# Two heads at a time on halves of TensorE's array, and probabilities divided before they are transposed

**Profiler page.** The page is one execution under the profiler, slowest core; times in us unless marked ns, Lnnn a source line. Parts: engine busy times, 40 slices in busy tenths (PEclk is TensorE's granted clock), DMA queues, the critical chain, the costliest instruction groups (busy, mean ns, idle before and its releaser), DMA issues.

```text
span 2226.2 us, 26268 instructions
## 1 busy us (share of the span) xinstructions
PE 2159.1 (97%) x10012; PEld 1786.9 (80%) x10012; DVE 1620.5 (73%) x1698; ACT 977.3 (44%) x1281; POOL 9.4 (0%) x21
## 2 busy tenths in 40 slices
PE   4799999999999999999999999999999999999998
PEld 3578888878888888888887888878888888888886
DVE  6999898987789988777668666587665545455546
ACT  4354444454444344434445444464444344434444
POOL 0000000000000000000000000000000000000000
PEclk9899999999999999999999999999999999999999
DMA  9978788958889999987755533348765555555543
GB/s 397 421 315 315 301 317 358 360 237 362 336 324 374 377 380 376 361 305 288 273 225 209 185 128 119 140 174 324 282 248 204 194 187 192 188 198 191 189 151 151
DMA packets 82559, 593.06 MB, mean 266 GB/s; under 512 B 9424, under 2 KB 9584, under 8 KB 10912
## 3 DMA queue, kind: packets, MB, share of 16 engines
q1 hardware_dynamic: 81216, 587.31, 68.6%
q0 software_dynamic: 1248, 4.44, 0.6%
HBM read 589.62 MB, written 2.10 MB: 266 GB/s over the span
## 4 chain that ended last, share of the span: by engine, by line
PE 86%; DVE 8%; DMA 3%; ACT 2%; DVEq 1%; issue 0%; SPq 0%; ACTq 0%
PE ps L1381 26%; PE ps L1383 26%; PE ps L1382 26%; PE ps L1369 3%; DVE w_lo L819 2%; DMA ada_raw<-in_ada 2%; DVE ada_raw L823 2%; PE ps L1476 1%; DMA raw<-in_ab_in 1%; PE ps L1409 1%; PE ps L1411 1%; PE ps L1410 1%; PE ps L1475 1%; PE ps L1494 0%; PE ps L1493 0%
## 5 line engine op out<-in xcount | busy, mean ns | idle before, releaser
L819 DVE TENSOR_TENSOR w_lo<-raw,w_hi 128x1024 fp32r<-128x1024 f32 x728 | 880.9, 1222 | 460.5 <-ACT w_hi L485 455.9
L485 ACT ACTIVATE w_hi<-raw 128x1024 fp32r<-128x1024 f32 x728 | 763.8, 1060 | 970.0 <-PE ps L1383 794.6
L1381 PE MATMUL ps<-w_hi,xT_hi 128*128 128x512 f32 x1940 | 769.2, 396 | 26.2 <-DVE xT_lo L1083 23.5
L1383 PE MATMUL ps<-w_hi,xT_lo 128*128 128x512 f32 x1940 | 760.3, 392 | 0.0
L1382 PE MATMUL ps<-w_lo,xT_hi 128*128 128x512 f32 x1940 | 759.8, 392 | 0.0
L1381 PEld LDWEIGHTS ps<-w_hi,xT_hi 128*128 128x128 f32 x1940 | 367.2, 189 | 106.2 <-DVE xT_lo L1083 25.8
L1383 PEld LDWEIGHTS ps<-w_hi,xT_lo 128*128 128x128 f32 x1940 | 366.9, 189 | 78.2
L1382 PEld LDWEIGHTS ps<-w_lo,xT_hi 128*128 128x128 f32 x1940 | 367.5, 189 | 74.2
L823 DVE SCALAR_TENSOR_TENSOR ada_raw<-ada_raw,cond 128x2048 f32<-128x2048 f32 x176 | 401.8, 2283 | 11.1 <-DMA ada_raw<-in_ada 9.7
L1381 PE MATMUL ps<-w_hi,hT_hi 128*128 128x512 f32 x896 | 351.6, 392 | 1.1 <-DVE work L1276 1.1
L1383 PE MATMUL ps<-w_hi,hT_lo 128*128 128x512 f32 x896 | 349.0, 390 | 0.0
(11 more groups left out here) (182 smaller groups left out, 955.3 us busy)
## 6 DMA issues: line engine op xcount, KB each, us to landing
ada_raw<-in_ada SPq DMA_DIRECT2D x176, 1024.0 KB, 6.7
raw<-in_ffn_in SPq DMA_DIRECT2D x176, 1024.0 KB, 4.9
raw<-in_ffn_out SPq DMA_DIRECT2D x88, 1024.0 KB, 4.9
raw<-in_ab_in SPq DMA_DIRECT2D x48, 1024.0 KB, 9.0
raw<-in_swa_in SPq DMA_DIRECT2D x20, 1024.0 KB, 5.2
raw<-in_ab_out SPq DMA_DIRECT2D x16, 1024.0 KB, 7.4
raw<-in_swa_out SPq DMA_DIRECT2D x16, 1024.0 KB, 4.8
spare<-in_ada SPq DMA_DIRECT2D x8, 1024.0 KB, 9.0
```

Source lines behind the costliest of these rows:

```text
L485: nc.scalar.activation(w_hi[:, p % PAIRS, :, :], raw[:, t % RAW, 2 * (p % 2):2 * (p % 2) + 2, :], ACT.Copy).then_inc(hi_ready, 1)
L819: tt(w_lo[:, p % PAIRS, :, :], raw[:, (p // 2) % RAW, 2 * (p % 2):2 * (p % 2) + 2, :], w_hi[:, p % PAIRS, :, :].bitcast(F32), ALU.subtract ...
L1381: mm(out, hi[:, kt, tok], w_hi[:, q % PAIRS, k, :], start=(kt == 2 * ps0), stop=False)
L1383: last = mm(out, lo[:, kt, tok], w_hi[:, q % PAIRS, k, :], start=False, stop=(kt == 2 * ps1 - 1))
```

**Timings so far.**

- time, median of 3 (lowest, highest): 2228.31 us (2227.92, 2229.03)
- span of the profiled execution: 2226.2 us
- TensorE matmuls busy, share of the span: 2159.1 us, 97%
- VectorE / ScalarE busy, share: 73% / 44%
- the attention of the second layer, from the first mask matmul of L1478 to the last: 1269.3 to 1401.1 us
- TensorE busy from 1300 to 1340 us, granted clock: 40.00 of 40.00 us, 1.00
- VectorE busy / ScalarE busy in the same 40 us: 25.69 us / 19.68 us
- VectorE, `w_lo` of 1024 elements per partition (L819): 1222 ns
- VectorE, one operation on 256 elements per partition (L1047): 416 ns
- ScalarE, `w_hi` (L485): 1060 ns

**Reference program.**

```python
mask = (rel >= 0) & (rel < C_WINDOW) & (k_pos[None, :] >= 0)
s = jnp.einsum('bkgqd,bksd->bkgqs', qi, kw).astype(jnp.float32) * scale
s = jnp.where(mask, s, -jnp.inf)
sink = jnp.broadcast_to(sink_logits, s.shape[:-1] + (1,))
p = jax.nn.softmax(jnp.concatenate([s, sink], axis=-1), axis=-1)[..., :-1]
return jnp.einsum('bkgqs,bksd->bkgqd', p.astype(v.dtype), vw)
...
return merge_heads(y) @ w_out + b_out
```

**Modification.** Scores: the masks of two heads go in with one wide matmul, and the two heads of a pair are computed from partitions 0 to 63 and 64 to 127, so that the keys need no zero-padded second copy. Outputs: values are the stationary operand and the transposed probabilities stream past them, two heads into the two column halves, so the result comes out transposed already. The division moves ahead of the transposes, onto the probabilities. Steps move in the tables; six of the eight units (`w` not in `C_BEHIND`) have all four transposes ahead of pair `c_base(w) + 4`.

```diff
-C_PE = {0: "scores", 3: "pT01", 4: "pT23", 6: "out", 7: "yT"}
-C_ACT = {4: "exps", 7: "copy0", 8: "copy2", 11: "hi"}
-C_DVE = {4: "tops", 6: "recip", 7: "copy1", 8: "copy3", 9: "y", 11: "lo"}
+C_PE = {0: "scores", 3: "pT01", 4: "pT23", 6: "out"}
+C_ACT = {4: "exps", 7: "copy0", 8: "copy2", 10: "hi"}
+C_DVE = {4: "tops", 6: "scale", 7: "copy1", 8: "copy3", 10: "lo"}
+C_BEHIND = (1, 3)
...
+            def scale_probs(u, pr):
+
+                recip(u, c=True)
+                heads = pr.rearrange("p (e i) n -> p e i n", e=2)
+                by = rden[:, 0, :, :].rearrange("p t (e i) -> p t e i", e=2)
+                for i in range(2):
+                    for t in range(TT):
+                        w = heads[:, :, i, 128 * t:128 + 256 * t]
+                        last = tt(w, w, by[:, t, :, i].unsqueeze(2).broadcast_to([P, 2, 128 + 128 * t]), ALU.mult)
+                    last.then_inc(probs_scaled, 1)
...
-            nc.vector.memset(work[:, 0:2048], 0.0)
...
+            def c_scores(half, c):
+
+                for e in range(2):
+                    mm(bank(4 + e).rearrange("p (i n) -> p i n", i=2), ident_b[:, :],
+                       mask_c[:, :, :].rearrange("p a s -> p (a s)").unsqueeze(1).broadcast_to([P, 2, SEQ]), start=True, stop=False)
+                    mm(bank(6 + e)[:, 0:2 * P].rearrange("p (i n) -> p i n", i=2), ident_b[:, :],
+                       mask_own.unsqueeze(1).broadcast_to([P, 2, P]), start=True, stop=False)
+                for i in range(2):
+                    for e in range(2):
+                        r = slice(64 * e, 64 * e + 64)
+                        mm(bank(6 + e)[:, i * P:(i + 1) * P], qT[r, 2 * half + i, 0:P], kT_c[r, c, 0:P],
+                           start=False, stop=i == 1)
+                    for e in range(2):
+                        r = slice(64 * e, 64 * e + 64)
+                        last = mm(bank(4 + e)[:, i * SEQ:(i + 1) * SEQ], qT[r, 2 * half + i, P:SEQ], kT_c[r, c, :],
+                                  start=False, stop=i == 1)
+                last.then_inc(scores_done, 1)
+
+            def c_outputs(pr, v):
+
+                for i in range(2):
+                    for e in range(2):
+                        mm(yT_c[64 * e:64 * e + 64, i, :], v(0), pr[:, 2 * e + i, 0:SEQ], start=True, stop=False)
+                    for e in range(2):
+                        last = mm(yT_c[64 * e:64 * e + 64, i, P:SEQ], v(1), pr[:, 2 * e + i, SEQ:3 * P], start=False, stop=True)
+                last.then_inc(yT_done, 1)
...
-                for k in range(8):
+                for k in range(4):
                     for t in range(TT):
...
+            def c_transposes(w, last_two):
+
+                u, pr = 4 + w, probs_c[w % 2]
+                if not last_two:
+                    pe.wait_ge(probs_scaled, 2 * w + 1)
+                    p_transposes(pr[:, 0, :], 6)
+                    p_transposes(pr[:, 2, :], 7)
+                    return
+                pe.wait_ge(probs_scaled, 2 * w + 2)
+                pe.wait_ge(yTl_done, u)
+                p_transposes(pr[:, 1, :], 3)
+                pe.wait_ge(qT_copied, 4 + min(w + 2, C_UNITS))
+                p_transposes(pr[:, 3, :], 2)
+
+            def c_ahead(g):
+
+                if g == 8:
+                    c_key_transposes()
+                for w in range(C_UNITS):
+                    if w not in C_BEHIND and g == c_base(w) + 4:
+                        c_transposes(w, False)
+                        c_transposes(w, True)
```

More of the change, by code:

```diff
@@ L239, in kernel_program @@
         c_cols = sb("c_cols", [P, KT])
-        mask_own = sb("mask_own", [P, P], BF16)
-        mask_prev = sb("mask_prev", [P, P], BF16)
+        mask_c = sb("mask_c", [P, 2, P], BF16)
+        mask_prev, mask_own = mask_c[:, 0, :], mask_c[:, 1, :]
         rope_ab = sb("rope_ab", [P, TT, 2, 128])
@@ L272, in kernel_program @@
         q_c = v_ab
-        y_c = ada_raw[:, 0, 0, :].rearrange("p (t n) -> p t n", t=TT)
-        k_c = work[:, 0:2048].rearrange("p (t g e n) -> p t g e n", t=TT, g=4, e=2)
+        k_c = work[:, 0:1024].rearrange("p (t g n) -> p t g n", t=TT, g=4)
         bias_c = work[:, 2048:2560]
@@ L278, in kernel_program @@
         rope_t = gate[:, 1536:2048]
-        kT_c = spare[:, :].rearrange("p (g s) -> p g s", g=8)
+        kT_c = spare[:, 0:1024].rearrange("p (g s) -> p g s", g=4)
+        yT_c = bank(3).rearrange("p (k s) -> p k s", k=2)
         v_c = ada_raw[:, 1, 0, :].rearrange("p (t n) -> p t n", t=TT)
@@ L360, in kernel_program @@
         probs_done = sem("probs_done")
+        probs_scaled = sem("c_probs_scaled")
         w_done = sem("w_done")
@@ L586, in exps @@
                     for h in range(4):
-                        src = ps[:, 4 * 512 + 256 * h:4 * 512 + 256 * h + 256] if t else \
-                            ps[:, 6 * 512 + 128 * h:6 * 512 + 128 * h + 128]
+                        at0 = (6 + h // 2) * 512 + 128 * (h % 2) if c else 6 * 512 + 128 * h
+                        src = ps[:, 4 * 512 + 256 * h:4 * 512 + 256 * h + 256] if t else ps[:, at0:at0 + 128]
                         last = nc.scalar.activation(pr[:, h, 128 * t:128 + 256 * t], src, ACT.Exp,
@@ L592, in exps, with copy_pT @@
                 last.then_inc(probs_done, 1)
-            def copy_pT(dst, done):
+            def copy_pT(dst, done, b=7):
                 act.wait_ge(pT_done, done)
-                nc.scalar.activation(dst, bank(7)[:, 0:384], ACT.Copy).then_inc(pT_act, 1)
+                nc.scalar.activation(dst, bank(b)[:, 0:384], ACT.Copy).then_inc(pT_act, 1)
             def sub_norm(u):
@@ L772, in c_stages @@
                     u, stage = 4 + w, C_ACT.get(g - c_base(w))
-                    pr = probs_c[w % 2]
+                    pr, ahead = probs_c[w % 2], w not in C_BEHIND
                     if stage == "exps":
@@ L776, in c_stages @@
                     if stage == "copy0":
-                        copy_pT(pr[:, 0, :], heads_before(u, "C") + 1)
-                    if stage == "copy2":
-                        copy_pT(pr[:, 2, :], heads_before(u, "C") + 3)
+                        copy_pT(pr[:, 0, :], heads_before(u, "C") + 1, 6)
+                    if stage == ("copy0" if ahead else "copy2"):
+                        copy_pT(pr[:, 1, :], heads_before(u, "C") + 3, 3)
                     if stage == "hi":
-                        y_hi(u, 2 * w, 2, 3)
+                        act.wait_ge(yT_done, u + 1)
+                        nc.scalar.activation(hT_hi[:, 2 * w:2 * w + 2, :], yT_c, ACT.Copy).then_inc(yTh_done, 1)
                 if g == 11:
                     act.wait_ge(kT_done, 5)
-                    nc.scalar.activation(kT_c[:, 0:4, :], bank(4, 2).rearrange("p (g s) -> p g s", g=4), ACT.Copy)
-                    nc.scalar.activation(kT_c[:, 4:8, :], bank(6, 2).rearrange("p (g s) -> p g s", g=4),
-                                         ACT.Copy).then_inc(kT_copied, 1)
+                    nc.scalar.activation(kT_c, bank(4, 2).rearrange("p (g s) -> p g s", g=4), ACT.Copy).then_inc(kT_copied, 1)
                 for c in range(4):
@@ L982, in tops @@
                 dve.wait_ge(scores_done, u + 1)
-                nc.vector.tensor_reduce(top[:, 0, :], bank(6).rearrange("p (h s) -> p h s", h=4), AX_X, ALU.max)
+                if c_at is None:
+                    nc.vector.tensor_reduce(top[:, 0, :], bank(6).rearrange("p (h s) -> p h s", h=4), AX_X, ALU.max)
+                else:
+                    s0 = ps[:, 6 * 512:8 * 512].rearrange("p (e n) -> p e n", e=2)[:, :, 0:256]
+                    nc.vector.tensor_reduce(top[:, 0, :].rearrange("p (e i) -> p e i", e=2),
+                                            s0.rearrange("p e (i s) -> p e i s", i=2), AX_X, ALU.max)
                 nc.vector.tensor_reduce(top[:, 1, :], bank(4, 2).rearrange("p (h s) -> p h s", h=4), AX_X, ALU.max)
@@ L995, in tops, with recip @@
                 nc.vector.tensor_scalar(negtop[:, :, :], top[:, :, :], -1.0, None, ALU.mult).then_inc(top_done, 1)
-            def recip(u, r=0, c=False):
+            def recip(u, c=False):
                 dve.wait_ge(probs_done, u + 1)
@@ L1001, in recip @@
                     dve.drain()
-                nc.vector.reciprocal(rden[:, r, :, :], den[:, :, :])
+                nc.vector.reciprocal(rden[:, 0, :, :], den[:, :, :])
                 dve.drain()
+            def scale_probs(u, pr):
[7 more added lines that the diff above has]
+                    last.then_inc(probs_scaled, 1)
             def combine(u):
@@ L1023, in copy_pT, with y_out @@
                 nc.vector.tensor_copy(dst, bank(b)[:, 0:384]).then_inc(pT_dve, 1)
-            def y_out(u, kind, r=0):
+            def y_out(u, kind):
                 dve.wait_ge(o_done, u + 1)
-                n, d = (4, 64) if kind == "C" else (4, 128)
                 if kind == "B":
@@ L1044, in y_out @@
                     for t in range(TT):
[L1045 to L1048, removed]
```

(68 more changed lines are left out.)

**After the run.** The edit cost 0.55% of the run time.

| | before | changed |
|---|---|---|
| median | 2228.19 us | 2240.99 us |
| lowest, highest | 2227.92, 2229.03 us | 2238.52, 2242.04 us |
| profiled execution's span | 2226.2 us | 2236.7 us |

The ratio is 1.0055, 95% interval 1.0043 to 1.0068: the kernel became slower by 12.8 us.

What follows compares the result with a forecast made beforehand. TensorE's issue time bounded the kernel before; afterwards a loop through VectorE's division would, giving back the 25 us saved and about 4 us more: 2228.3 + 4 to 5 = 2233 us, range 2221 to 2243.

Steps and rivals of the forecast that it cites:

- The gain of the array halves: TensorE's attention: scores fall to about 2.1 us, outputs to about 1.3 us, four transposes go; 25 us saved in all.
- The new wait: TensorE ahead of the transposes: arrives after about 10 us, transposes end about 14.3 us behind the scores; stands some 4 us.
- What sets the length of the wait: VectorE's chain: 11.0 us from first maximum to reciprocals, about 2.0 us of division, 0.65 us of previous unit's output ahead.
- a loop of 19.8 us instead of 19.2: Attention unit's loop through the division: 19.2 us, or 19.8 us where the evacuation waits for its own pair.
- the price of a stall: Attention loop gives back all savings and costs 0.1 to 0.7 us a unit on top, about 4 us over eight units.
- The pace before: TensorE in attention before the change: never idle, its own issue time sets the pace, 19.1 us a unit.
- The way to the other side: VectorE's chain 1.5 us a unit shorter through overlap and engines running ahead: about 2219 us; faster by over 0.2%: chance 0.2.

**Why the prediction was right in its direction and small in its size.**

The kernel became 12.8 us slower because TensorE now stands idle ahead of the transposes of the probabilities, until VectorE has divided them: 24.8 us in all, and the transposes and pairs behind the long stalls took 10.6 us more, 8.3 of them by the lower clock, against 22.4 us that the array halves saved.

- **The gain of the array halves.** Forecast: 3.1 us a unit, 25 us in all, if two heads really run side by side. It arrived nearly in full: scores went from 3.49 to 2.26 us, outputs from 2.62 to 1.45 us, and about 0.4 us of transposes went, 2.8 us a unit, 22.4 us over eight.
- **The new wait.** Forecast: TensorE stands some 4 us ahead of the transposes, since it gets there 10 us behind the scores and VectorE has divided only some 14 us behind them. Right in kind, and close in size: 3.6 us in six units, 1.7 and 1.3 us in the two whose transposes come in two steps. This is the main cause of the outcome. Before, what waited for the reciprocals was the division of an output, off TensorE's path. With the transposes freed of the wait, and the multiplications left out, the kernel took 2215.5 us, 25.5 us less than the changed kernel's 2241.0. With the multiplications alone left out it took 2227.4 us: about half of the 25.5 us is the work of dividing, and half is that TensorE must wait until VectorE's order comes to the reciprocals at all, each with the slow clock that goes with it. With the division ahead of the transposes alone put into the kernel before it took 2261.5 us, 33 us more than before.
- **What sets the length of the wait.** Forecast: a chain of 11.0 us from the first maximum to the reciprocals, as unit 0 had before the change. Unit 0 had 11.0 us after it too; over the eight units it was 10.3 to 13.1 us before and 10.3 to 12.8 us after. In five of the six units with a long stall the part that counts is shorter and begins with TensorE itself: VectorE stood for 0.70 to 1.17 us until TensorE's last pair ahead of the stall was done, then evacuated that pair's block (1.23 us), took the previous remainder (0.68 us), formed the reciprocals and divided one half. In unit 6 that is 3.3 us, against a stall of 3.43 us of idle time. The forecast knew this case, a loop of 19.8 us instead of 19.2, and made it too short: in the kernel whose stalls were filled with matmuls, with a clock of 1.00 behind them, it was 20.6 to 20.9 us from scores to scores.
- **The step that failed: the price of a stall.** The sum put in a stall at the time for which TensorE stands, a loop of 19.2 to 19.8 us a unit against 19.1 before, and came to 4 to 5 us in all. Measured were 12.8 us, and in the units with the long stall 20.4 to 22.4 us from scores to scores. What it left out is the time behind the stall: in unit 0, after 3.44 us of idle time, the granted clock was 0.51 for the next 3.4 us, and twelve transposes with the pair behind them took 5.77 us instead of 4.41. That is 8.3 us over six units. It is shown by the kernel whose six long stalls were filled with 15 otherwise useless matmuls each: TensorE had to stand at least as long, the clock stayed at 1.00 behind them, and the time fell by 6.7 us, to 2234.3 us.
- **Luck in the sum.** That 8.3 us is also about what lies between the forecast 4 to 5 us and the measured 12.8 us is in part chance, since other terms were off both ways. The pace before was 19.4 us a unit (1281.42 to 1397.70 for six), not 19.1, which makes the forecast loss too large by 0.3 us a unit. Units 1 and 3, priced like the rest, took only 18.5 and 18.1 us. Against that the loops of the units with the long stall, but for unit 0, were 0.8 to 1.7 us above the forecast even at full clock. In other terms: the forecast had 25 us saved and 29 to 30 us paid, and the traces show 22.4 us saved and 35.4 us paid.
- **The way to the other side**, a chain 1.5 us shorter a unit, did not come. VectorE did run ahead, so far that it waited 4.43 us for ScalarE's weight tiles and then 0.70 to 1.17 us for TensorE's own pair; running ahead could not shorten a stall that starts with that pair.
- The range, 2221 to 2243 us, held the time, near its slow edge.

Not separated by a run are the two parts of the transposes' excess beside the clock (the wait for the second half of the division, 0.37 us a unit from the filled kernel's 1.57 us against 1.2) and how much the remainder of the previous unit's output, now ahead of the reciprocals, adds by its 0.68 us. Nor did any run move the reciprocals and the division ahead of the evacuation, in VectorE's order, which is what the rows of unit 6 suggest.

**What to carry to other kernels.**

When a step is moved from behind a busy engine's work to ahead of it, add up the chain that feeds it, in the feeding engine's own order, and compare its end with the time at which the busy engine will now arrive. Look above all for a link of that chain that waits for the busy engine itself, as the evacuation of the last pair did here: from it on the stall has a fixed length, 3.4 to 3.6 us of idle time in five units, and an earlier start of the rest of the chain does not shorten it. Price a stall of TensorE of a few microseconds at its length and the slow stretch behind it, here 1.4 us on 3.6. Here 90 useless matmuls in such gaps made the kernel 6.7 us faster; useful work pulled forward into them was not tried.

**What the runs showed of the hardware that was not expected.**

- In the changed kernel the granted clock fell behind a stall and not in it: 1.00 in the idle stretch from 1278.1 to 1281.6 us, 0.51 in the 3.4 us behind it. It could fall later still: behind 3.43 us of idle time in unit 6 it was 0.99 for the 1.6 us of the transposes (1406.4 to 1408.0) and 0.50 for the next 3.0 us.
- Idle times of like length were not followed alike. In the kernel that leaves out the multiplications, pairs of 3.2 to 4.0 us followed idle times of 2.43 to 2.54 us in units 0, 2, 5, 6 and 7, while behind 2.55 us in unit 4 the pair took 2.85 us. In the kernel with filled stalls, 2.46 and 2.49 us in units 1 and 3 were followed by 4.41 and 4.22 us, and in the one without the wait for the division a clock of 0.50 followed 2.21 us in unit 5. In the changed kernel the pairs behind 1.56 and 1.17 us in units 1 and 3 took 2.82 and 2.85 us.
- Two fp32 matmuls on 64 rows each, in two PSUM banks, ran at nearly twice the rate of one: 0.76 us for two heads' 128 and 256 columns, where one head took 0.72 us (0.88 us less three masks at 0.05 us).
- Masks for two heads in one matmul saved nothing by themselves: two of 512 and two of 256 columns took 0.75 us a unit (1266.99 to 1267.74), against some 0.65 us for the twelve of 128 columns, and the 0.75 us have the change to half rows in them: the last of the four took 0.20 us from start to start, the second, of the same size, 0.11 us.
